# Cached values as the moving operand past 32-query weight strips, and cached scores in strips, in a stick-breaking attention layer

## The diff under test

- Values (`cache_values`, now in two parts, after slots 5 and 7): the stationary operand is 32 columns of turned queries (two streams of 16), the moving one the 256 columns of two caches. A part takes four caches, as two pairs in turn, each pair at its own 32 PSUM partitions of `bank_s` and so in its own strip of the array's columns. Before the first part two full matmuls (L1114 in the changed kernel) put the new rows' share into `bank_s`. Of each 32 by 256 result half is used.
- The result has queries on partitions: ACT copies `bank_s` to `orow` (`copy_old_rows`, L1264), PE turns it with two transposes (`turn_old`, L1131), ACT copies two strided groups (`copy_o`), all in slot 8.
- Scores: `qbd` holds 32 columns per cache, the result goes to the 32 partitions of its pair, and `K_ORDER` lets neighbours lie in different strips.
- Loads: the values have four buffers, loaded four at a time (1 MB) after each part; at the start of attention four loads are issued where there were two. POOL fills `qbd` with two copies instead of one; the plan has 38 steps.

```diff
+K_ORDER = [0, 2, 1, 3, 4, 6, 5, 7]
+OLD_VALUES = (SAMPLE_UNIT + 1, SAMPLE_UNIT + 3)
+OLD_OUT = UNITS - 1
...
         def load_v(h, b):
-            sp.dma_start(vc[:, b % 2, :, :], cache_v[b][:, :, bass.ds(h, 1), :].rearrange("p n o d -> p n (o d)")
-                         ).then_inc(v_in[b % 2], 16)
+            sp.dma_start(vc[b // 2 % 2][:, b % 2, :, :],
+                         cache_v[b][:, :, bass.ds(h, 1), :].rearrange("p n o d -> p n (o d)")
+                         ).then_inc(v_in[b % 4], 16)
...
-                if slot > SAMPLE_UNIT:
-                    for b in range(2):
-                        next_cache("v", load_v, 2 * (slot - SAMPLE_UNIT - 1) + b)
+                if slot in OLD_VALUES:
+                    part = OLD_VALUES.index(slot)
+                    if nxt or part == 0:
+                        hold(sp, old_ok, 2 * h + part + 1)
+                        for b in range(4):
+                            load_v(h + part, 4 * (1 - part) + b)
...
+            cache = K_ORDER[b]
+            q = cache // 2 * 2 * DS
+            pe.matmul(c.bank_s[q:q + 2 * DS, 0:PAST], qbd[:, cache * 2 * DS:(cache + 1) * 2 * DS], kt[:, b % 2, :],
+                      start=cache % 2 == 0, stop=cache % 2 == 1).then_inc(kq_ok, 1)
...
+        def cache_values(h, par, plan, part):
+            if part == 0:
+                pe.wait_ge(t_out, turn_bank(h, plan, ("a", SAMPLE_UNIT, 1))[0] + 1 + 2)
+                for r in range(2):
+                    pe.matmul(c.bank_s[:, r * P:(r + 1) * P], ats[:, PAST:PAST + P], v[:, par, SAMPLE_TILE, :],
+                              start=r == 0, stop=False, skip_group_check=True)
+            for b in range(4):
+                pe.wait_ge(v_in[b], 16 * (2 * h + part + 1))
+            for n in range(PAST // P):
+                for pair in range(2):
+                    q = 32 * (2 * part + pair)
+                    mm = pe.matmul(c.bank_s[q:q + 32, 0:2 * P], ats[:, n * P + q:n * P + q + 32],
+                                   vc[pair][:, :, n, :], start=False, stop=n == PAST // P - 1,
+                                   skip_group_check=True)
+            mm.then_inc(old_ok, 1)
+        def turn_old(h, plan, r):
+            num, bank = turn_bank(h, plan, ("v", r))
+            pe.wait_ge(old_out, h + 1 + 1)
+            pe.wait_ge(t_out, num + 1)
+            pe.transpose(bank[:, 0:P], orow[:, r * P:(r + 1) * P], c.ident[:, :]).then_inc(t_full, 1)
...
+        def copy_old_rows(h):
+            act.wait_ge(old_ok, 2 * h + 2)
+            act.activation(orow, c.bank_s[:, 0:2 * P], ACT.Copy).then_inc(old_out, 1)
```

More of the change, by code:

```diff
@@ L679 @@
 FIRST_P, NPROJ = TILES + 1, TILES + 3
-FIRST_T, NT, NGROUPS = TILES, 44, 14
+FIRST_T, NT, NGROUPS = TILES, 38, 14
 def width(u):
@@ L726, in slot_steps @@
             after += [("k", 2 * slot)] + groups[2:] + [("k", 2 * slot + 1)]
-        if slot > SAMPLE_UNIT and slot < UNITS:
-            after += [("v", 2 * (slot - SAMPLE_UNIT - 1)), ("v", 2 * (slot - SAMPLE_UNIT - 1) + 1)]
+        if slot == OLD_OUT:
+            after += [("v", 0), ("v", 1)]
         if slot >= 2 and nxt:
@@ L769, in attention @@
     beta, keep, at, ats, kc, vc, kt = buf.beta, buf.keep, buf.at, buf.ats, buf.kc, buf.vc, buf.kt
+    orow = ats[:, 0:2 * P]
     qbd, ot, zs = buf.qbd, buf.ot, buf.zs
@@ L786, in attention @@
     k_in = [c.sem(f"cache_k_in{s}") for s in range(2)]
-    v_in = [c.sem(f"cache_v_in{s}") for s in range(2)]
+    v_in = [c.sem(f"cache_v_in{s}") for s in range(4)]
+    old_ok, old_out = c.sem("cache_values_ok"), c.sem("cache_values_out")
     qbd_ok = c.sem("q_block_ok")
@@ L1057, in cache_scores @@
             if b == 0:
-                pe.wait_ge(qbd_ok, h + 1)
+                pe.wait_ge(qbd_ok, 2 * h + 2)
+                pe.wait_ge(old_out, h + 1)
             pe.wait_ge(t_out, turn_bank(h, plan, ("k", b))[0] + 1 + 2)
-            pe.matmul(c.bank_s[:, 0:PAST], qbd[:, b * P:(b + 1) * P], kt[:, b % 2, :],
-                      start=b == 0, stop=b == NB - 1).then_inc(kq_ok, 1)
+            cache = K_ORDER[b]
+            q = cache // 2 * 2 * DS
+            pe.matmul(c.bank_s[q:q + 2 * DS, 0:PAST], qbd[:, cache * 2 * DS:(cache + 1) * 2 * DS], kt[:, b % 2, :],
+                      start=cache % 2 == 0, stop=cache % 2 == 1).then_inc(kq_ok, 1)
         def turn_a(h, par, plan, u, g):
@@ L1090, in weigh @@
             mm.then_inc(pv_ok, 1)
-        def cache_values(h, par, plan, b):
-            num, bank = turn_bank(h, plan, ("v", b))
-            pe.wait_ge(t_out, num + 1)
[L1096 to L1103, removed]
+        def cache_values(h, par, plan, part):
+            if part == 0:
+                pe.wait_ge(t_out, turn_bank(h, plan, ("a", SAMPLE_UNIT, 1))[0] + 1 + 2)
+                for r in range(2):
+                    pe.matmul(c.bank_s[:, r * P:(r + 1) * P], ats[:, PAST:PAST + P], v[:, par, SAMPLE_TILE, :],
+                              start=r == 0, stop=False, skip_group_check=True)
+            for b in range(4):
+                pe.wait_ge(v_in[b], 16 * (2 * h + part + 1))
[9 more added lines that the diff above has]
+            pe.wait_ge(old_out, h + 1 + 1)
+            pe.wait_ge(t_out, num + 1)
+            pe.transpose(bank[:, 0:P], orow[:, r * P:(r + 1) * P], c.ident[:, :]).then_inc(t_full, 1)
         def head(h, par, pairs, nxt, nxt2):
@@ L1148, in head @@
                     cache_scores(h, plan, 2 * slot + 1)
+                if slot in OLD_VALUES:
+                    cache_values(h, par, plan, OLD_VALUES.index(slot))
             if nxt:
@@ L1274, in head @@
                     turned(step)
+                if slot == OLD_OUT:
+                    copy_old_rows(h)
                 if slot == LATE_Z and not nxt:
@@ L1301, in scalar @@
         act.sem_inc(beta_ok, 1)
+        act.sem_inc(old_out, 1)
         for t in range(TILES):
@@ L1641, in late_buffers @@
         b.zs = c.sb(ctx, "silu_z", [P, LIVE])
-        b.vc = c.sb(ctx, "cache_v_rows", [P, 2, PAST // P, P])
+        b.vc = [c.sb(ctx, "cache_v_rows0", [P, 2, PAST // P, P])]
         b.kt = c.sb(ctx, "cache_k_turned", [P, 2, PAST])
```

22 lines of the change are left out of this document (13 added, 9 removed).

## The computation

```python
def stick_breaking(q, k, v, q_pos, k_pos):
    z = jnp.einsum('bqhd,bkhd->bhqk', q, k).astype(jnp.float32) * scale
    mask = (k_pos[None, :] < q_pos[:, None])[None, None]
    log_beta = jax.nn.log_sigmoid(z)
    log_1m_beta = jnp.where(mask, jax.nn.log_sigmoid(-z), 0.0)
    suffix = lax.cumsum(log_1m_beta, axis=3, reverse=True) - log_1m_beta
    a = jnp.where(mask, jnp.exp(log_beta + suffix), 0.0)
    return jnp.einsum('bhqk,bkhd->bqhd', a.astype(v.dtype), v)

def sample_layer(h, k_past, v_past, ...):
    ...
    k_all = jnp.concatenate([k_past.astype(k.dtype), k], axis=1)
    v_all = jnp.concatenate([v_past.astype(v.dtype), v], axis=1)
    o = stick_breaking(q, k_all, v_all, q_pos, k_pos)
```

## Where the time went without the edit

| | us |
|---|---|
| median of 3 runs (lowest, highest) | 1839.08 (1826.38, 1845.79) |
| span of the profiled execution, first to last instruction | 1838.3 |
| PE busy in it | 1802.0 (98%) |
| DVE, ACT, POOL busy | 562.2, 518.2, 364.3 |
| chain that ended last: share on PE | 96% |

### Profiler output for the unedited kernel

How to read it: one execution, slowest core, us unless ns; L and a number is a source line. 1 busy time by engine, 2 the same in 40 slices (tenths; PEclk the granted TensorE clock), 3 DMA queues, 4 the chain that set the end, 5 groups by cost and what they waited for, 6 DMA issues and landing times.

```text
span 1838.3 us, 28271 instructions
## 1 busy us (share of the span) xinstructions
PE 1802.0 (98%) x10445; PEld 1696.6 (92%) x10445; DVE 562.2 (31%) x912; ACT 518.2 (28%) x1265; POOL 364.3 (20%) x324
## 2 busy tenths in 40 slices
PE   8999999999999999999999999999999999899998
PEld 7999999998999999888988898888989888799998
DVE  5333333323000000133342434324243433454311
ACT  6221212221111111243342434324243433422111
POOL 3121212211121221330211203021121200331211
PEclk9999999999999999999999999989999999889999
DMA  4111111111222212422232323213232122434344
GB/s 154 46 46 34 34 46 46 45 35 36 72 83 68 79 63 83 129 74 68 64 97 75 96 61 101 61 58 96 74 100 61 49 61 68 136 126 146 86 111 126
DMA packets 227898, 142.23 MB, mean 77 GB/s; under 512 B 8150, under 2 KB 220710, under 8 KB 227804
## 3 DMA queue, kind: packets, MB, share of 16 engines
q1 hardware_dynamic: 227804, 140.94, 25.9%
HBM read 112.98 MB, written 27.93 MB: 77 GB/s over the span
## 4 chain that ended last, share of the span: by engine, by line
PE 96%; DMA 1%; issue 1%; ACT 1%; SPq 1%; DVE 0%; POOL 0%; DVEq 0%; ACTq 0%; POOLq 0%
PE bank_p L70 21%; PE bank_p L71 20%; PE bank_p L72 20%; PE bank_o L1088 6%; PE bank_z L1040 4%; PE bank_t L1101 3%; PE bank_s L1060 3%; PE bank_o L71 3%; PE bank_o L70 3%; PE bank_o L72 3%; PE bank_t L1077 2%; PE bank_t L1053 2%; PE bank_z L71 1%; PE bank_z L70 1%; PE bank_z L72 1%
## 5 line engine op out<-in xcount | busy, mean ns | idle before, releaser
L70 PE MATMUL bank_p<-x_hi,w_hi 128*128 128x384 f32 (+1 forms) x1024 | 349.9, 342 | 5.0 <-ACTq L551 4.3
L71 PE MATMUL bank_p<-x_lo,w_hi 128*128 128x384 f32 (+1 forms) x1024 | 347.6, 339 | 0.0
L72 PE MATMUL bank_p<-x_hi,w_lo 128*128 128x384 f32 (+1 forms) x1024 | 347.4, 339 | 0.0
L153 POOL TENSOR_TENSOR w_lo<-w_raw,w_hi 128x1024 fp32r<-128x1024 f32 x56 | 139.5, 2490 | 557.0 <-ACT w_hi L148 557.0
L70 PE MATMUL bank_p<-wqkv_hi,x_hi 128*128 128x384 f32 (+1 forms) x640 | 226.3, 354 | 4.0 <-DVE v_rows L1326 4.0
L71 PE MATMUL bank_p<-wqkv_lo,x_hi 128*128 128x384 f32 (+1 forms) x640 | 217.7, 340 | 0.0
L72 PE MATMUL bank_p<-wqkv_hi,x_lo 128*128 128x384 f32 (+1 forms) x640 | 217.7, 340 | 0.0
L70 PEld LDWEIGHTS bank_p<-x_hi,w_hi 128*128 128x128 f32 x1024 | 193.2, 189 | 7.2 <-POOL w_lo L153 4.6
L72 PEld LDWEIGHTS bank_p<-x_hi,w_lo 128*128 128x128 f32 x1024 | 193.1, 189 | 0.0
L71 PEld LDWEIGHTS bank_p<-x_lo,w_hi 128*128 128x128 f32 x1024 | 193.1, 189 | 0.0
L1343 DVE TENSOR_TENSOR_SCAN one_minus_beta<-one_minus_beta 128x1040 f32<-128x1040 f32 (+8 forms) x72 | 108.0, 1500 | 66.9 <-ACT one_minus_beta L1192 66.3
(11 more groups left out here) (204 smaller groups left out, 3146.3 us busy)
## 6 DMA issues: line engine op xcount, KB each, us to landing
w_raw<-in_w_in SPq DMA_DIRECT2D x48, 512.0 KB, 3.8
cache_k_rows<-in_cache_k SPq DMA_DIRECT2D x64, 256.0 KB, 3.0
cache_v_rows<-in_cache_v SPq DMA_DIRECT2D x64, 256.0 KB, 3.0
wqkv_raw<-in_w_in SPq DMA_DIRECT2D x24, 512.0 KB, 5.3
m_part_scratch<-gates_out SPq DMA_DIRECT2D x8, 576.0 KB, 2.8
gate_scratch<-gates_out SPq DMA_DIRECT2D x8, 576.0 KB, 2.8
gate_s<-gate_scratch SPq DMA_DIRECT2D x8, 576.0 KB, 3.9
m_part<-m_part_scratch SPq DMA_DIRECT2D x8, 576.0 KB, 4.9
```

The source lines that it names most:

```text
L70: pe.matmul(out, lh(k), rh(k), start=k == 0, stop=False)
L71: pe.matmul(out, lh(k), rl(k), start=False, stop=False)
L72: mm = pe.matmul(out, ll(k), rh(k), start=False, stop=k == KC - 1)
L153: pool.tensor_tensor(self.lo[:, s, :, :], self.raw[:, s, :, :], self.hi[:, s, :, :].bitcast(F32), ALU.subtract).then_inc(self.lo_ok, 1)
```

## Measured

Run time went down by 3.1%.

The changed kernel takes 1781.76 us (median of four runs, 1779.28 to 1786.61) against 1840.64 for the kernel before: a ratio of 0.969, 95% interval 0.965 to 0.973. It is faster by 3.1%; the forecast was 1779 us. Its profiled span is 1777.7 us, where the sum gave 1778.8.

A forecast was written before the change was run, and what follows sets the result against it. PE was taken as the bound, busy 1802.0 of 1838.3 us. Values -28.4, scores -13.8, clock -14.4, last head -5 and start +2.1 sum to -59.5 us: 1778.8 of span, forecast 1779 us, range 1768 to 1822.

The forecast's parts named there:

- Values, -4.06 us per head, -28.4 in heads 0 to 6: Cached values: four slots of 2.15 us replaced by 4.54 us a head, with two strips working at once.
- Scores, -0.43 us per pair: Cached scores, all eight heads: middle two of four records overlap, 1.29 us instead of 1.72; -13.8 us in all.
- Going in and out of strips at 0: Six stretches per head, 48 in all: taken as free from a 0.12 us handover, between 0 and 14.4 us.
- The bound of 0.30 us: Upper price per stretch of strips, read from 16-row matmuls: eight records with two of them take 1.19 us against 0.89.
- Clock, -14.4: Behind slots 7 and 8: nine of twelve clock falls go, all six of slot 8, half of slot 7's; 1.6 us each.
- Last head, -5 and its share of the scores: Last head at clock 0.50: values save 6.5 us, 5 taken because loaded outputs also set its end; scores' share 1.7.
- Start, +2.1: Start of attention: two more 256 KB loads ahead of the store PE waits for, at 253 GB/s, cost 2.1 us.
- the list of waits: Sign: PE's waits in the changed kernel should show nothing new over 2 us but the store at the start.
- strips one after another: Rival, chance 0.20: f32 passes of two matmuls cannot run together; scores save 0, values 7.4 us; 1821 us.
- falls at score pairs or bursts: Rival, chance 0.07: the clock falls in strips, at all 42 stretches in seven heads; +41 us, 1879 us.
- Emptying: Rival, chance 0.07: each change of division empties the array, 0.30 us a stretch, 14.4 us more; 1793 us.
- the clock was given back: Opposite of a rival, chance 0.11, that all falls stay since slots 5 and 7 are no shorter; 1793 us.

The follow-up runs named there:

- scores in turn: The changed kernel with the score caches in natural order, so both matmuls of a pair lie in the same strip: 1805.74 us.
- The split burst: The changed kernel with the second opening full matmul of each head's first burst moved between the strips' matmuls: 1785.37 us in one run.
- the two runs in turn: The changed kernel with both matmuls of a score pair in one strip, 1805.74 us, or with each value burst ordered pair by pair, 1795.8 us.

## Review

### Why the prediction was right

The sum came out within 1.1 us of the profiled span, on the mechanism that it named: two strips at once, fewer values and fewer falls. Its terms did not come out that well: their errors cancelled, and that the sum is within 1.1 us is luck.

- *Values, -4.06 us per head, -28.4 in heads 0 to 6.* The burst was put at 1.94 us and took 1.86 and 1.85. With what the matmuls around the bursts paid, the values saved 3.8 us a head.
- *Scores, -0.43 us per pair.* A pair saves 0.73 us, not 0.43: I let only the middle two of four records overlap, and all do. With 0.20 us paid on either side of it, 0.53 is left, but in slot 1 the wait for a copy eats it: 3 x 0.53 - 0.06 = 1.5 us a head instead of 1.7.
- *Going in and out of strips at 0.* This choice was wrong. The bound of 0.30 us, which I turned down for the 0.12 us handover of the earlier trace rows, is nearly right: 0.32 measured. The earlier trace rows were read correctly, but are no measure of this: their 16 weight columns hand over at no price, and a stretch of 32 columns in a single strip (scores in turn) pays it. What makes the difference is not shown. Over the 42 stretches of heads 0 to 6 that is 13 us. It was paid for by the fuller overlap: one pair and one burst are 0.43 and 0.22 us shorter than I had them, before that price.

  The Trainium skill (TensorEngine Tiling (Array Packing), Key Properties) says that changing the tiling mode drains the engine. The split burst agrees with it, at 0.32 us for a way out and in; the page gives no figure, and no run shows that it is an emptying that takes this time. The sum with such a price, 1793 us, still missed, because of that overlap.
- Together values and scores give 3.8 + 1.5 = 5.3 us a head and 5.16 are measured: 36.1 us in seven heads, where the two terms had 28.4 + 12.1 = 40.5.
- *Clock, -14.4.* The step that failed is "I count half of its six falls as gone": all 12 went, 19.2 us by 1.6 each, and they went without the cached values as well. The waits at the loop's turn (4.6 us in the earlier trace rows, 3.5 now) and one low stretch of the clock less there give 2.7 more. Those two are not the change's: in repeated runs of the changed kernel the low stretch came at either turn, or both. 36.1 + 19.2 + 2.7 = 58.0; the table has 57.8.
- *Last head, -5 and its share of the scores.* -4.0. That its end hangs on the loaded outputs was seen, and "three output loads follow 1 MB of values" stood there as the case against; it should have had a price. It made the path of the loaded outputs the one that ends the head, and held PE for 5.5 us on the way; moving one load took 3.5 to 6.4 us off this head, against three profiles of the changed kernel. Its other premise failed too: it took the clock at 0.50 for the values of this head in both kernels, and over the whole head the clock is now 0.91, against 0.80 before. So the term's size is right only because a wait that it left out and clock that it did not count on worked against each other; how much each did is not measured.
- *Start, +2.1.* +0.9 in the profiled execution; repeated runs of the changed kernel began the first head between 799.7 and 804.3, so this term is smaller than its scatter.

Of the signs that were named, the list of waits failed: PE's 5.5 us for `a_turned` was new. Of the rivals, the two runs in turn refute strips one after another, and in heads 0 to 6 no run shows falls at score pairs or bursts. Emptying had the size of its price right and the time wrong; in these heads the clock was given back in full.

### What to carry to other kernels

When a product has few rows, it can pay to make the few the stationary operand and to let the many stream: 32 weight columns, 256 moving, and neighbours in issue order in different strips. Count one price for each stretch, in and out together, so keep the strips' work together rather than spread over many stretches. And when transfers are gathered into larger bursts in one queue, look at each transfer that now stands behind them: here moving such loads at the start and in the last head gave 7.5 and 3.5 us, of which the change had cost only a part.

### What I had not expected of the hardware

- Two f32 matmuls in two strips overlap fully, although each is two records that follow each other: 0.99 against 1.84 us for the same four records, a factor of 1.86 with the 0.13 us that both pay. The Trainium skill (TensorE: Matmul & The Clock Gate, Measured speedup vs the span model) has 2.38 for three strips, by which an estimate for two was 1.59; the measurement is better, and decides.
- With eight records for one strip in front of eight for another, the burst took 2.73 us, less than the 3.44 us of one after another. The trace's records show why: the first record of the second strip starts at 862.16, beside the fifth of the eight of the first (862.15), so four records of each run together, and 2.73 - 0.13 = 2.60 us is 12 records of 0.215. Other lengths were not tried.
